# Expert stage: the first two U tiles without gate matrices take no fetched rows, the sixteen behind them 3.5 rows each

## The chip, the cores and the metric

One program on one core of a Trainium2 chip. The metric is the device time of one execution in microseconds (us). Five engines run side by side and meet only at semaphores: TensorE (PE, with its weight loads PEld), VectorE (DVE), ScalarE (ACT), GpSimd (POOL) and SyncE (SP), which here only issues DMAs. The core's 16 DMA engines carry the transfers that SP, ACT and POOL issue.

## The reference, cut to what matters

The program is two transformer blocks over 512 tokens of width 1024. The change lies in the expert layer of the first:

```python
def expert_block(args):                       # per block of 128 tokens
    xb, ib, gb = args                         # tokens, 128 expert numbers of each token, their gates
    u = expert_u[ib]
    h = jax.nn.gelu(jnp.einsum('lkd,ld->lk', u, xb), approximate=False)
    return jnp.einsum('lk,lkd->ld', gb * h, expert_v[ib])
```

There are 16,384 experts, each with a row of U and a row of V (1024 floats each); a token uses 128 of them.

## The kernel before, in words

The function `peer` computes the expert layer in two ways at once. For 384 of the 512 tokens it is dense: U is read in 64 tiles of 256 experts (1 MB each), PE multiplies each tile by the 384 tokens, ACT applies the Gelu, and the result h (0.39 MB a tile) is stored to HBM; a second pass reads it back, multiplies it by gate matrices, and multiplies the product by the 64 tiles of V. For the last 128 tokens (one token on each partition) it is sparse: for s = 0 to 127, POOL fetches one expert row for each token with an indirect DMA (128 rows of 4 KB, 0.524 MB; `fetch_u`, L1476), and DVE takes its dot product with the token (`dot`, L1608). This text calls that "row s" and "dot s".

The U tiles are numbered t = 0 to 63 and fall into three stretches:

- t = 0 to 21 run beside the choice of the experts.
- t = 22 to 45 (`A_END` to `B_END`) run beside the building of the gate matrices. Three dots stand in each tile's DVE work: dots 0 to 71 (`EARLY` = 72).
- t = 46 to 63 are the tiles without gate matrices. The remaining 56 dots (72 to 127) are spread over them. This is the stretch that the change touches.

In that stretch each engine has its own order, written out by hand:

- DVE, in its loop t: `low_u(t + 2)` (L1496: the low part of U tile t + 2, which PE needs), then that loop's dots, in order of s. At t = 60 and 61 a `weigh` stands between, at t = 62 and 63 a `low_v` (the low parts for the first two V tiles).
- PE, tile t: 48 matmuls (`hidden`, L42 to L44). It waits for the high and low part of tile t, and for the Gelu of tile t - 2 to have emptied the PSUM banks.
- ACT, loop t: `split_u(t + 2)` (L1333, the high part of tile t + 2; waits for that tile to have landed and for PE to have finished tile t - 1, a ring of three buffers), then two Gelus for tile t (L1339); the Gelus wait until the h of tile t - 2 has been stored.
- SP, loop t: the load of U tile t + 4 (L1249, waits for `low_u(t + 2)`, since it goes into the buffer that `low_u` read), up to t = 48 also what is left of the gate matrices' stores (1 MB pieces, two at t = 46 and one each at 47 and 48, L1264), at t = 57 and 58 the loads for the first two V tiles (`load_v`, 1.8 MB each), then the store of h of tile t (L1253).
- POOL: the fetches, in order of s. Rows 0 to 83 go round three buffers; row s is fetched when dot s - 3 is done. From row 84 on (`MORE`) there are five buffers, so row s waits for dot s - 5; the two new ones lie where the gate matrices were, and rows 87 and 88 wait only for those to be stored.

The spread over the 18 tiles, by `upto(s, steps, i)` = ceil(s * i / steps): 4 dots at t = 46, then 3 a tile, with a fourth at t = 55: dots 72 to 75 at t = 46, 76 to 78 at 47, 79 to 81 at 48, 82 to 84 at 49, 85 to 87 at 50, and so on; 107 to 109 at t = 57, 125 to 127 at t = 63.

```python
for t in range(B_END, NU):
    if t + AHEAD < NU:
        low_u(t + AHEAD, t + AHEAD)
    if t in (NU - 4, NU - 3):
        weigh(t - NU + 4, t - NU + 4, 16)
    if t in (NU - 2, NU - 1):
        low_v(t - NU + 2, t - NU + 2)
    for s in range(upto(NS - EARLY, NU - B_END, t - B_END), upto(NS - EARLY, NU - B_END, t - B_END + 1)):
        dot(EARLY + s)
```

After the last dot, DVE goes on with the V tiles from the third on.

Of the kernel before, what the change touches and what calls it, by code (L numbers as in the profile page):

```python
# [1113 lines left out]
def peer(nc, hh, hl, x, ident, drams, g_dram, h_dram, load, store, first_q):  # L1114
# [7 lines left out]
    NS, GU, GV, EACH, AHEAD, DRAWN = PEER_H * PEER_K, 3, 8, 3, 2, 2  # L1122
    rest = slice(TD, T)
    NU = NKEYS // UB
    A_END, B_END = 22, 22 + TD // PER
    BODY = 8
    EARLY, PARTS = (B_END - A_END) * EACH, 4
    MORE = EARLY + 4 * EACH

    def u_slot(s):  # L1130
        return s % GU if s < MORE else (s - MORE) % (GU + 2)

# [6 lines left out]
    def upto(s, steps, i):  # L1139
        return -(-s * i // steps)  # L1140

    with Phase(nc, "pe") as ph:
# [101 lines left out]
        with nc.Block() as block:  # L1244
# [248 lines left out]
            def _(dve):  # L1493
                def low_u(t, r):
                    dve.wait_ge(u_hi, t + 1)
                    dve.tensor_tensor(ul[r % RING][:], u_raw[r % 2], uh[r % RING][:].bitcast(F32), ALU.subtract).then_inc(u_lo, 1)  # L1496
# [108 lines left out]
                def dot(s):  # L1605
                    row = gu[u_slot(s)][:]
                    dve.wait_ge(gu_in[u_slot(s)], 16 * u_turn(s) + 16)
                    dve.scalar_tensor_tensor(row, row, 1.0, xs[:], ALU.mult, ALU.mult,  # L1608
                                             accum_out=dots[:, s:s + 1]).then_inc(dot_ok, 1)
# [27 lines left out]
                def weigh(t, r, count):  # L1637
                    dve.wait_ge(h_in[r], count)
                    dve.wait_ge(g_in[r], count)
                    w = hw[r][:].rearrange("p e (g t) -> p g e t", t=GT)  # L1640
                    dve.tensor_tensor(w, w, gate[r][:], ALU.mult).then_inc(w_ok, 1)

                def low_v(t, r):
                    dve.wait_ge(wv_hi, t + 1)
                    dve.tensor_tensor(wlo[r][:], hw[r][:], whi[r][:].bitcast(F32), ALU.subtract).then_inc(wv_lo, 1)
                    dve.wait_ge(v_hi, t + 1)
                    dve.tensor_tensor(vl[r][:], v_raw[r][:], vh[r][:].bitcast(F32), ALU.subtract).then_inc(v_lo, 1)  # L1647
# [5 lines that stand above are left out]
                        weigh(t - NU + 4, t - NU + 4, 16)  # L1653
                    if t in (NU - 2, NU - 1):
                        low_v(t - NU + 2, t - NU + 2)
                    for s in range(upto(NS - EARLY, NU - B_END, t - B_END), upto(NS - EARLY, NU - B_END, t - B_END + 1)):
                        dot(EARLY + s)
                dve.wait_ge(act_ok, 1)
                dve.tensor_tensor(gs[:], dots[:], gs[:], ALU.mult).then_inc(wts_ok, 1)
# [1290 lines left out]
def program(nc, a, out):  # L2950
# [8 lines left out]
    with ExitStack() as top:  # L2959
# [30 lines left out]
        with ExitStack() as moe:  # L2990
            x = sb("xu", [P, NT, D], F32, moe)
            peer(nc, hh, hl, x, ident, [a[n] for n in ("pq_w", "keys", "iota", "u_w", "v_w", "u_rows", "pre_gain0")], g_dram, h_dram, x1_dram, x2_dram, pe_first)
# [99 lines left out]
```

## Time and profile before

| | us |
|---|---|
| median of 3 runs | 3066.44 |
| lowest, highest | 3062.43, 3069.53 |
| the profiled execution's own time | 3068.61 |
| its span, first to last instruction | 3066.8 |
| mean granted TensorE clock | 0.967 |
| PE busy | 2833.7 (92%) |
| DVE busy | 1836.6 (60%) |
| ACT busy | 1205.0 (39%) |
| POOL busy | 661.1 (22%) |

Times in the rows below are counted from the span's start. A row of the timeline gives the start, the duration, the engine, the line of the kernel, the operation, what it writes and reads, and in brackets how long its engine had been idle before it and what ended that idle time. "issue" there means that nothing which the profile shows ended it. The granted clock is a share of full speed (1.00 is 2.4 GHz).

### The profile page before, as it was taken

The page shows a single profiled execution, that of the slowest core. Times are in us where ns is not written, and L with a number is a line of the kernel's source. Part 1 is how long each engine was busy: PE and PEld are TensorE (multiplying, and loading weights), DVE is VectorE, ACT ScalarE, POOL GpSimd, SP SyncE. Part 2 cuts the span into 40 slices and gives each one's busy share as a digit, 9 for nine tenths or more (in the row PEclk, how much of TensorE's full clock was granted, in tenths as well). Part 3 has the DMA queues.
Part 4 walks back from the last instruction along what each step waited for, and adds up shares of the span by engine and source line. Part 5 has one row for each costly group of instructions (what it writes and reads, how often), then busy time and mean ns, then how long its engine had stood idle before and what let it go on. Part 6 is the DMA issues. An engine that isn't in the chain of part 4 may idle for free. (4 is left out here: it accounts for less than half of the span.)

```text
span 3066.8 us, 39238 instructions
## 1 busy us (share of the span) xinstructions
PE 2833.7 (92%) x14634; PEld 2443.7 (80%) x14634; DVE 1836.6 (60%) x3338; ACT 1205.0 (39%) x2120; POOL 661.1 (22%) x401
## 2 busy tenths in 40 slices
PE   7989789999989999999999999799969979999998
PEld 6879458779889999998788888688757757788877
DVE  4434543359997888666788887635924544344442
ACT  3433552232326766432333333367434433222221
POOL 0012110003332333365232322043022320000000
PEclk9999899999999999999999999899989989999999
DMA  3201112333436888999999999567365431322222
GB/s 125 83 30 56 50 53 85 137 135 126 141 113 235 287 315 301 332 382 383 356 361 354 361 358 353 181 183 219 117 199 159 141 120 63 110 96 96 96 103 69
DMA packets 251468, 572.34 MB, mean 187 GB/s; under 512 B 43616, under 2 KB 152032, under 8 KB 222272
## 3 DMA queue, kind: packets, MB, share of 16 engines
q1 hardware_dynamic: 212160, 426.56, 41.5%
q0 software_dynamic: 36864, 134.23, 11.2%
q10 hardware_dynamic: 2304, 9.70, 0.9%
q8 instruction: 85, 1.39, 0.2%
q14 instruction: 55, 0.45, 0.0%
HBM read 486.38 MB, written 84.02 MB: 186 GB/s over the span
## 5 line engine op out<-in xcount | busy, mean ns | idle before, releaser
L42 PE MATMUL pe_ps<-hh,pe_uh 128*128 128x384 f32 x1024 | 351.3, 343 | 19.6 <-issue 16.8
L44 PE MATMUL pe_ps<-hh,pe_ul 128*128 128x384 f32 x1024 | 345.2, 337 | 0.0
L43 PE MATMUL pe_ps<-hl,pe_uh 128*128 128x384 f32 x1024 | 345.1, 337 | 0.0
L42 PE MATMUL pe_ps<-pe_vh,pe_whi 128*128 128x512 f32 x768 | 299.5, 390 | 3.4 <-DVE pe_vl L1647 3.4
L43 PE MATMUL pe_ps<-pe_vl,pe_whi 128*128 128x512 f32 x768 | 299.5, 390 | 0.0
L44 PE MATMUL pe_ps<-pe_vh,pe_wlo 128*128 128x512 f32 x768 | 299.4, 390 | 0.0
L1476 POOL DMA_INDIRECT pe_gu<-in_u_rows,pe_urow x128 | 199.3, 1557 | 309.3 <-DVE pe_gu L1608 283.3
L1484 POOL DMA_INDIRECT pe_gv<-in_v_w,pe_vrow x128 | 156.5, 1223 | 332.3 <-DVE pe_acc L1617 318.5
L42 PEld LDWEIGHTS pe_ps<-hh,pe_uh 128*128 128x128 f32 x1024 | 194.9, 190 | 21.9 <-issue 21.6
L1608 DVE SCALAR_TENSOR_TENSOR pe_gu<-pe_gu,pe_xs 128x1024 f32<-128x1024 f32 x128 | 155.1, 1220 | 88.7 <-DMA pe_gu<-in_u_rows,pe_urow 88.4
L43 PEld LDWEIGHTS pe_ps<-hl,pe_uh 128*128 128x128 f32 x1024 | 195.0, 190 | 0.3
L44 PEld LDWEIGHTS pe_ps<-hh,pe_ul 128*128 128x128 f32 x1024 | 194.4, 190 | 0.0
L1426 ACT ACTIVATE pe_whi<-pe_hw 128x768 fp32r<-128x768 f32 x64 | 54.2, 846 | 339.0 <-PE pe_ps L44 301.8
L1647 DVE TENSOR_TENSOR pe_vl<-pe_v_raw,pe_vh 128x2048 fp32r<-128x2048 f32 x64 | 146.7, 2292 | 54.5 <-ACT pe_vh L1428 54.5
L1496 DVE TENSOR_TENSOR pe_ul<-xu,pe_uh 128x2048 fp32r<-128x2048 f32 x64 | 157.3, 2461 | 25.3 <-ACT pe_uh L1333 25.3
L1333 ACT ACTIVATE pe_uh<-xu 128x2048 fp32r<-128x2048 f32 x64 | 122.4, 1912 | 126.9 <-DMA xu<-in_u_w 82.8
L42 PEld LDWEIGHTS pe_ps<-pe_vh,pe_whi 128*128 128x128 f32 x768 | 144.6, 188 | 34.3 <-issue 4.2
L44 PEld LDWEIGHTS pe_ps<-pe_vh,pe_wlo 128*128 128x128 f32 x768 | 144.6, 188 | 30.0
L43 PEld LDWEIGHTS pe_ps<-pe_vl,pe_whi 128*128 128x128 f32 x768 | 144.5, 188 | 29.9
L1617 DVE SCALAR_TENSOR_TENSOR pe_acc<-pe_gv,pe_gs,pe_acc 128x1024 f32<-128x1024 f32 x127 | 162.5, 1279 | 0.4
L1339 ACT ACTIVATE pe_hs<-pe_ps 128x384 f32<-128x384 f32 x128 | 60.7, 485 | 166.5 <-PE pe_ps L44 120.7
L1428 ACT ACTIVATE pe_vh<-pe_v_raw 128x2048 fp32r<-128x2048 f32 x64 | 121.8, 1903 | 2.6 <-DMA pe_v_raw<-in_v_w 2.6
(589 smaller groups left out, 6985.8 us busy)
## 6 DMA issues: line engine op xcount, KB each, us to landing
xu<-in_u_w SPq DMA_DIRECT2D x64, 1024.0 KB
pe_v_raw<-in_v_w SPq DMA_DIRECT2D x64, 1024.0 KB, 8.3
hidden_scratch<-pe_hs SPq DMA_DIRECT2D x64, 384.0 KB
gate_scratch<-pe_stage SPq DMA_DIRECT2D x24, 1024.0 KB, 10.9
pe_hw<-hidden_scratch SPq DMA_DIRECT2D x64, 384.0 KB
pe_gate<-gate_scratch SPq DMA_DIRECT2D x64, 384.0 KB
gf_raw<-in_gdn_w SPq DMA_DIRECT2D x16, 1024.0 KB, 7.2
gb_pk<-pk_scratch SPq DMA_DIRECT2D x64, 256.0 KB, 2.8
```

Of the source, the lines that this page charges most:

```text
L42: pe.matmul(out, lh, rh, start=start, stop=False)
L43: pe.matmul(out, lh, rl, start=False, stop=False)
L44: return pe.matmul(out, ll, rh, start=False, stop=stop)
L1333: act.activation(uh[r % RING][:], u_raw[r % 2], ACT.Copy).then_inc(u_hi, 1)
L1339: act.activation(hs[r % 2][:, e, :], ps[:, 2 * (r % 2) + e, 0:TD], ACT.Gelu).then_inc(gelu_ok, 1)
L1428: act.activation(vh[r][:], v_raw[r][:], ACT.Copy).then_inc(v_hi, 1)
L1476: pool.indirect_dma_start(gu[u_slot(s)][:], None, urows_dram, bass.IndirectOffsetOnAxis(urow[:, s:s + 1], 0)).then_inc(gu_in[u_slot(s)], 16)
L1484: pool.indirect_dma_start(gv[s % GV][:], None, vrows_dram, bass.IndirectOffsetOnAxis(vrow[:, s:s + 1], 0)).then_inc(gv_in[s % GV], 16)
L1496: dve.tensor_tensor(ul[r % RING][:], u_raw[r % 2], uh[r % RING][:].bitcast(F32), ALU.subtract).then_inc(u_lo, 1)
L1608: dve.scalar_tensor_tensor(row, row, 1.0, xs[:], ALU.mult, ALU.mult, accum_out=dots[:, s:s + 1]).then_inc(dot_ok, 1)
L1617: dve.scalar_tensor_tensor(acc[:], gv[s % GV][:], gs[:, s:s + 1], acc[:], ALU.mult, ALU.add).then_inc(acc_ok, 1)
L1647: dve.tensor_tensor(vl[r][:], v_raw[r][:], vh[r][:].bitcast(F32), ALU.subtract).then_inc(v_lo, 1)
```

## The change

A constant `HOLD = 2` is added. The 56 dots behind `EARLY` are spread over the last 16 of the 18 tiles instead of over all 18: none at t = 46 and 47, then 4 and 3 in turn. Dots 72 to 75 now stand at t = 48, 76 to 78 at 49, 79 to 82 at 50, 83 to 85 at 51, 86 to 89 at 52, and so on; 104 to 106 at t = 57, 121 to 124 at 62, 125 to 127 at 63. Nothing else is changed: the fetches keep their order, their buffers and their waits.

```diff
     MORE = EARLY + 4 * EACH
+    HOLD = 2
...
-                    for s in range(upto(NS - EARLY, NU - B_END, t - B_END), upto(NS - EARLY, NU - B_END, t - B_END + 1)):
+                    late = NU - B_END - HOLD
+                    for s in range(upto(NS - EARLY, late, max(t - B_END - HOLD, 0)), upto(NS - EARLY, late, max(t - B_END - HOLD + 1, 0))):
                         dot(EARLY + s)
```

## Rows read from the trace of the kernel before

**Rows 1.** Windows, tiles 46 to 63 and the V tiles: length, busy per engine, clock, DMA, GB/s

```profile
1268.00:1428.50 160.50, 150.26 (x845) 149.06 (x844) 105.26 (x128) 50.15 (x55) 83.65 (x54) 0.98 0.96 370
1428.50:1930.00 501.50, 498.10 (x2190) 411.74 (x2189) 400.51 (x313) 160.10 (x122) 156.52 (x128) 1.00 0.99 358
```

**Rows 2.** Timeline of PE: tile 46's first matmul, every gap, the first V matmul

```profile
1263.98 0.42 PE L42 MATMUL pe_ps<-hh,pe_uh 128*128 128x384 f32 x1
...
1298.73 0.41 PE L42 MATMUL pe_ps<-hh,pe_uh 128*128 128x384 f32 x1 [1.21 <-issue]
...
1312.15 0.66 PE L42 MATMUL pe_ps<-hh,pe_uh 128*128 128x384 f32 x1 [4.86 <-issue]
...
1323.59 0.41 PE L42 MATMUL pe_ps<-hh,pe_uh 128*128 128x384 f32 x1 [1.37 <-issue]
...
1409.84 0.41 PE L42 MATMUL pe_ps<-hh,pe_uh 128*128 128x384 f32 x1 [2.80 <-ACT pe_hs L1339]
...
1428.13 0.39 PE L42 MATMUL pe_ps<-pe_vh,pe_whi 128*128 128x512 f32 x1
```

**Rows 3.** Windows inside tiles 46 to 63, columns as in the first group

```profile
1268.00:1285.20 17.20, 17.20 (x101) 17.20 (x100) 9.16 (x10) 5.69 (x6) 6.30 (x5) 1.00 0.95 355
...
1312.10:1323.50 11.40, 10.07 (x48) 9.78 (x48) 5.69 (x8) 2.90 (x3) 7.20 (x6) 0.86 0.93 335
...
1329.20:1409.80 80.60, 77.83 (x450) 77.51 (x448) 58.02 (x72) 25.55 (x27) 47.35 (x32) 1.00 1.02 410
1409.80:1423.00 13.20, 13.16 (x67) 13.19 (x68) 9.51 (x10) 8.85 (x10) 5.26 (x4) 0.87 0.72 269
```

**Rows 4.** Timeline of DVE: dots 72, 75, 78, 81, 84, 115, 127; low_u(51), low_u(54)

```profile
1270.11 1.22 DVE L1608 SCALAR_TENSOR_TENSOR pe_gu<-pe_gu,pe_xs 128x1024 f32<-128x1024 f32 x1
...
1281.76 1.23 DVE L1608 SCALAR_TENSOR_TENSOR pe_gu<-pe_gu,pe_xs 128x1024 f32<-128x1024 f32 x1 [4.72 <-DMA pe_gu<-in_u_rows,pe_urow]
...
1295.19 1.23 DVE L1608 SCALAR_TENSOR_TENSOR pe_gu<-pe_gu,pe_xs 128x1024 f32<-128x1024 f32 x1 [5.86 <-DMA pe_gu<-in_u_rows,pe_urow]
...
1308.61 1.22 DVE L1608 SCALAR_TENSOR_TENSOR pe_gu<-pe_gu,pe_xs 128x1024 f32<-128x1024 f32 x1 [7.69 <-DMA pe_gu<-in_u_rows,pe_urow]
...
1309.76 2.29 DVE L1496 TENSOR_TENSOR pe_ul<-xu,pe_uh 128x2048 fp32r<-128x2048 f32 x1
...
1320.05 1.22 DVE L1608 SCALAR_TENSOR_TENSOR pe_gu<-pe_gu,pe_xs 128x1024 f32<-128x1024 f32 x1 [5.71 <-DMA pe_gu<-in_u_rows,pe_urow]
...
1333.90 2.29 DVE L1496 TENSOR_TENSOR pe_ul<-xu,pe_uh 128x2048 fp32r<-128x2048 f32 x1
...
1397.67 1.22 DVE L1608 SCALAR_TENSOR_TENSOR pe_gu<-pe_gu,pe_xs 128x1024 f32<-128x1024 f32 x1 [2.12 <-DMA pe_gu<-in_u_rows,pe_urow]
...
1434.66 1.23 DVE L1608 SCALAR_TENSOR_TENSOR pe_gu<-pe_gu,pe_xs 128x1024 f32<-128x1024 f32 x1 [2.62 <-DMA pe_gu<-in_u_rows,pe_urow]
```

**Rows 5.** Timeline of POOL: the fetches of rows 83 and 84

```profile
1302.03 0.94 POOL L1476 DMA_INDIRECT pe_gu<-in_u_rows,pe_urow  x1 [0.30 <-issue]
1310.12 2.75 POOL L1476 DMA_INDIRECT pe_gu<-in_u_rows,pe_urow  x1 [7.15 <-DVE pe_gu L1608]
```

**Rows 6.** Timeline of ACT: split_u(49), split_u(50), the Gelus of tiles 59 and 60

```profile
1273.69 1.92 ACT L1333 ACTIVATE pe_uh<-xu 128x2048 fp32r<-128x2048 f32 x1 [0.61 <-DMA xu<-in_u_w]
...
1281.30 1.91 ACT L1333 ACTIVATE pe_uh<-xu 128x2048 fp32r<-128x2048 f32 x1
...
1396.45 0.87 ACT L1339 ACTIVATE pe_hs<-pe_ps 128x384 f32<-128x384 f32 x2 [11.89 <-DMA hidden_scratch<-pe_hs]
...
1409.20 0.87 ACT L1339 ACTIVATE pe_hs<-pe_ps 128x384 f32<-128x384 f32 x2 [7.20 <-DMA hidden_scratch<-pe_hs]
```

**Rows 7.** Timeline of SP's queue: the stores of h of tiles 57 and 58

```profile
1376.84 0.95 SPq L1253 DMA_DIRECT2D hidden_scratch<-pe_hs  x1
...
1393.22 3.38 SPq L1253 DMA_DIRECT2D hidden_scratch<-pe_hs  x1
```

## The prediction, made before the changed kernel ran

> **What bounds the kernel now.** I read the windows by stage first, then PE's timeline for its gaps, then, for each gap, the engine whose work ends last before it. The V tiles behind the changed stretch are PE's own: busy 498.10 of 501.50 us, with the DMA engines at 0.99 of their time [rows 1]. So what the change is worth is by how much it moves the first V matmul, at 1428.13 [rows 2], provided DVE has the third V tile ready as it has now.
>
> Tile 46 starts at 1263.98 [rows 2]. Ten tiles without a gap lie between the starts at 1323.59 and 1409.84, less the 2.80 of idle at the end [rows 2]: 83.45 us, so 8.345 a tile, and 18 tiles would take 150.2. They take 1428.13 - 1263.98 = 164.15. The 13.9 lost are four gaps, 1.21, 4.86, 1.37 and 2.80, in all 10.24 [rows 2], and two stretches behind the longer gaps in which the granted clock averaged 0.86 and 0.87 instead of 1.00 [rows 3], part of them at the 1.2 GHz level: 0.14 x 11.4 = 1.6 and 0.13 x 13.2 = 1.7. Behind the gaps of 1.21 and 1.37 no such loss shows.
>
> The first three gaps, 7.44 plus 1.6 of clock, 9.0 in all, are the **front**. They end when DVE has done a low_u: low_u(51) runs from 1309.76 for 2.29, and PE starts tile 51 at 1312.15 [rows 2, 4]. DVE is late because it stood 7.69 before dot 81, waiting for its row [rows 4]. With three buffers, row s is fetched only after dot s - 3, so dots 72, 75, 78, 81, 84 form a chain of round trips, and their starts are 11.65, 13.43, 13.42 and 11.44 apart [rows 4]. The last has no gate store beside it. A loop of three dots therefore cannot be shorter than a round trip, and PE's tile is 8.345.
>
> The fourth gap, 2.80 plus 1.7 of clock, 4.5 in all, is the **back**. Tile 62 waits for the Gelu of tile 60, which waits 7.20 for the store of h of tile 58 [rows 2, 6]. That store was issued at 1393.22, behind both V loads, and the Gelu ran at 1409.20 [rows 6, 7]: 16.0 later. From 1329 to 1410 the DMA engines are full: share 1.02, 410 GB/s [rows 3]. The reader is to see two limits in one stretch: latency in front, bandwidth behind.
>
> **What the change removes.** Dots 72 to 78, seven of 1.22 [rows 4], and their waits leave DVE's loops 46 and 47. low_u(49) then needs only split_u(49), at 1273.69 for 1.92 [rows 6], and ends near 1278.0 instead of 1285.2 (dot 75 at 1281.76, its 1.2 and the 2.29). The loads of U behind it go out some 7 earlier. low_u(50) can't follow so far: split_u(50) waits for PE to finish tile 47, and runs at 1281.30 for 1.91 now [rows 6]; so low_u(50) ends at 1285.5. Tiles 46 to 50 are then safe: tile 50 is due at 1263.98 + 4 x 8.345 = 1297.4. The gap of 1.21 goes.
>
> **What it moves.** The chain of round trips does not get shorter, it starts later: dot 72 at 1285.5 instead of 1270.11. Rows 72 to 74 are fetched behind dots 69 to 71, as now; POOL then stands until dot 72 is done, at 1286.7. The first trip has one gate store beside it (the one at t = 48), so it lies between 11.44 and 13.43; I take 12.1, nearer to the 11.65 [rows 4]. The next ones have none: 11.44 each.
>
> - dot 75 at 1297.6; low_u(51) ends at 1301.1, due 1305.7: no gap.
> - dot 78 at 1309.0; low_u(52) ends at 1312.5, due 1314.0: no gap.
> - dot 81 at 1320.5, 82 behind it; low_u(53) ends near 1325.2, due 1322.4: PE waits 2.8.
> - dot 84 at 1331.9, 85 at 1333.1; low_u(54) ends at 1336.6, due 1325.2 + 8.345 = 1333.5: PE waits 3.1, and I add 1.6 of clock.
>
> So the front costs 7.5 instead of 9.0. Its gaps move from tiles 50 to 52 to tiles 53 and 54. The price of these four lines hangs on one thing, the round trip: at 10.4 each, the two gaps shrink to about nothing; at 13.4 each, they are 8 longer.
>
> The fetch's own part of that trip is read in rows: POOL's instruction takes 2.75 for row 84, which it starts while low_u(51) runs, and 0.94 for row 83 [rows 4, 5]. The Trainium skill, SBUF — State Buffer, "Who interferes with whom", says that a VectorE tensor_tensor with both inputs in SBUF contends only with GpSimd's reads, and infers that generating descriptors, which writes, is not held up. By that, 1.8 would come off each trip and the front would be free; here the 2.75 beside a tensor_tensor speaks against it, and the rows decide.
>
> **What is late next.** At the time when low_u(54) starts (1333.90 now [rows 4], 1334.3 then) the kernel before has done dots up to 90, the changed one up to 85. Five rows are owed, 5 x 0.524 MB. From dot 84 to dot 115 DVE now needs 1397.67 - 1320.05 = 77.6 for 31 dots, 2.50 each [rows 4]; a loop of 3.5 dots is then 8.75, more than PE's 8.345, where 3.11 dots were 7.8. So the lead over PE that DVE now builds before the V loads is not built. Dot 103 is 18 behind dot 85: low_u(59) ends at about 1333.1 + 45 + 3.5 = 1381.6, tile 59 is due at 1336.6 + 1.6 + 41.7 = 1379.9. PE waits 1.7.
>
> SP issues the V loads behind that low_u, and h of tile 57 behind them, some 2 later: 1383.6 instead of 1376.84. If it lands as late as now, 1396.45 - 1376.84 = 19.6 [rows 6, 7], at 1403.2, the Gelus of 0.87 free tile 61's banks at 1404.1; due 1398.3. The next store keeps its 12.75 behind it (1409.20 - 1396.45 [rows 6]), so tile 62 starts near 1416.8 instead of 1409.84. Two tiles more, with the clock's loss already inside that wait, give 1433.5: **5.3 later** than now. This is the upper bound of the likeliest case.
>
> The lower bound comes from bytes. When h of tile 58 is issued, the same U, V, h and gate bytes have gone out in both kernels, and the changed one has three rows fewer (106 instead of 109 at the end of loop 57): 1.57 MB at 410 GB/s [rows 3] are 3.8 us. With as much idle DMA time as now, tile 62 starts 3.8 **earlier**, and not more. I see no reason for less: the first two loops keep the DMA engines busy with U and gate stores, but the four round trips, 3.0 MB in 11.44 each, leave them part idle as before. I take the middle, +1.
>
> At the end DVE has ten dots behind low_u(63) instead of nine, 1.2 more; the wait of 2.62 before dot 127 [rows 4] and the 0.72 DMA share after 1409.8 [rows 3] cover it, and I count nothing. If that cover fails, the third V tile is 1.2 late, once.
>
> **The sum** against the profiled execution's own 3068.61: front -1.5, and the later waits +2.5 (so that the end moves by the +1 taken): 3069.6. That execution lies 2.17 above the median of the runs, so the runs should come out at 3067.4. What a measurement here can tell from no change is 0.2%, 6.1 us.
>
> **The rivals.**
>
> - *The front is free and stays free.* Without the gate stores and with U loaded ahead, the round trips shrink to 10 or less. Then all 9.0 are saved: 3059.6, in the runs 3057.4. For it: the two trips beside gate stores are 2 longer than that without. Against it: 11.44 is measured with hardly anything beside it but one U tile, one h and rows, and these remain; and the back has to come earlier by as much, though the bytes allow 3.8 unless the shorter trips fill the DMA. The Trainium skill, DMA: Bandwidth & Descriptors, "Anatomy of one DMA", gives 2.0 us plus bytes over 436 GB/s for one such transfer: 3.2 us as an estimate from that page of the Trainium skill, which would give this case; row 84 needed 1320.05 - 1312.87 = 7.2 after POOL was done [rows 4, 5].
> - *The owed rows meet the V loads* (slower). If the five owed rows stand ahead of h of tiles 57 and 58 in the DMA, 2.62 MB at 410 GB/s are 6.4, and a second drop of the clock costs 1.7: +8.1, 3076.7, in the runs 3074.5. It decides if low_u(59) ends after 1382. Against it: the queue of rows is never more than five deep.
> - *DVE is late for the V tiles.* The dots run past the end by two rows and the third V tile waits: +2 to +3, in the runs 3069. Against it: 0.72 of DMA share after 1409.8 leaves 3.7 us free.
>
> That the change does not do what it says is excluded: the slices give none at t = 46 and 47, 4 at 48, and end at 56.
>
> **How the numbers follow.** Likeliest, the gain in front given back behind: 0.47, its own range 3062.6 to 3071.7 in the runs (-3.8 to +5.3). Front free: 0.22. Owed rows: 0.23. Late for V: 0.08. So faster by over 0.2% 0.22, within 0.2% 0.55, slower 0.23. The range reaches from near the full gain, 3058.5, past the owed rows with a little more waiting, 3076.
>
> **What would show it.** In the changed profile: dot 72 starts near 1285.5; PE has no gap before tile 53; the starts of dots 75, 78, 81, 84 lie 11 to 12 apart; PE waits at tiles 53 and 54, 4 to 7 in all; the Gelus of tiles 59 and 60 wait for h longer than 11.89 or 7.20; the first V matmul lies within 1424 to 1434. I am wrong if the trips are 10 or less (then faster), or if the DMA share falls clearly below 1.0 between 1340 and 1400, since then bandwidth is not what takes the gain back.

## The result and the profile after

The changed kernel is **slower by 0.27%**: 3075.23 us median (7 runs) against 3066.44, ratio 1.0027 with a 95% interval of 1.0018 to 1.0037. By the ratio that is 8.3 us (the medians differ by 8.8), just over the 6.1 that the prediction called the least that a measurement here can tell. It lies inside the whole range, 3058.5 to 3076, but above the likeliest case's own, 3062.6 to 3071.7: nearest is the rival with the owed rows, 3074.5. The profiled execution took 3072.89, its span 3071.1.

PE's timeline of the changed kernel: the first matmul of tile 46, every gap up to the V tiles, and the gaps in the V tiles.

```profile
1259.38 0.42 PE L42 MATMUL pe_ps<-hh,pe_uh 128*128 128x384 f32 x1
...
1320.93 0.41 PE L42 MATMUL pe_ps<-hh,pe_uh 128*128 128x384 f32 x1 [3.05 <-issue]
...
1333.13 0.45 PE L42 MATMUL pe_ps<-hh,pe_uh 128*128 128x384 f32 x1 [3.64 <-issue]
...
1352.57 0.41 PE L42 MATMUL pe_ps<-hh,pe_uh 128*128 128x384 f32 x1 [0.97 <-issue]
...
1378.83 0.41 PE L42 MATMUL pe_ps<-hh,pe_uh 128*128 128x384 f32 x1 [1.03 <-issue]
...
1400.41 0.66 PE L42 MATMUL pe_ps<-hh,pe_uh 128*128 128x384 f32 x1 [4.69 <-ACT pe_hs L1340]
...
1413.86 0.41 PE L42 MATMUL pe_ps<-hh,pe_uh 128*128 128x384 f32 x1 [2.74 <-ACT pe_hs L1340]
...
1432.15 0.39 PE L42 MATMUL pe_ps<-pe_vh,pe_whi 128*128 128x512 f32 x1
...
1449.23 0.47 PE L42 MATMUL pe_ps<-pe_vh,pe_whi 128*128 128x512 f32 x1 [0.57 <-DVE pe_vl L1648]
...
1462.55 0.77 PE L42 MATMUL pe_ps<-pe_vh,pe_whi 128*128 128x512 f32 x1 [4.88 <-DVE pe_vl L1648]
```

Tile 46 starts 4.6 earlier than in [rows 2], which is a difference between two executions ahead of the change (in e6 and e12 below, which leave everything ahead of it as it was, it starts at 1259.05 and 1259.32). So everything below is counted from tile 46's first matmul. The **stretch** from there to the first V matmul is 172.77 us, against 164.15 before: 8.6 longer, and that is the whole of the loss: from the first V matmul to the end of the span the two take 1638.7 and 1639.0. The waits, counted by 8.345 a tile, stand at tiles 53 and 54, then 56, 59, 61 and 62. Their sum is 16.12 against 10.24. The rest is the clock, in windows of the changed kernel (columns as in [rows 1]):

```profile
1317.90:1333.10 15.20, 8.56 (x48) 8.27 (x48) 8.81 (x11) 3.27 (x4) 9.42 (x7) 1.00 0.81 284
1333.10:1345.00 11.90, 11.87 (x59) 11.90 (x60) 7.95 (x11) 1.98 (x2) 7.88 (x6) 0.86 0.97 351
...
1352.60:1400.40 47.80, 42.09 (x240) 41.50 (x241) 35.08 (x45) 10.93 (x12) 30.11 (x21) 0.98 0.99 378
1400.40:1413.90 13.50, 10.76 (x49) 10.47 (x49) 8.98 (x12) 2.83 (x4) 4.80 (x4) 0.83 1.03 416
1413.90:1427.00 13.10, 13.10 (x67) 13.10 (x68) 9.27 (x10) 8.87 (x10) 6.03 (x6) 0.87 0.79 286
```

0.14 x 11.9, 0.02 x 47.8, 0.17 x 13.5 and 0.13 x 13.1 are 6.6 us lost to the lower clock, an estimate made as the prediction made its 3.3 for the kernel before.

DVE's timeline of the changed kernel: dots 72, 75, 78 and 81, low_u(53), dots 84 and 85, low_u(54), and further on low_u(59).

```profile
1280.85 1.22 DVE L1609 SCALAR_TENSOR_TENSOR pe_gu<-pe_gu,pe_xs 128x1024 f32<-128x1024 f32 x1
...
1292.82 1.22 DVE L1609 SCALAR_TENSOR_TENSOR pe_gu<-pe_gu,pe_xs 128x1024 f32<-128x1024 f32 x1 [8.46 <-DMA pe_gu<-in_u_rows,pe_urow]
...
1304.44 1.23 DVE L1609 SCALAR_TENSOR_TENSOR pe_gu<-pe_gu,pe_xs 128x1024 f32<-128x1024 f32 x1 [5.89 <-DMA pe_gu<-in_u_rows,pe_urow]
...
1315.97 1.23 DVE L1609 SCALAR_TENSOR_TENSOR pe_gu<-pe_gu,pe_xs 128x1024 f32<-128x1024 f32 x1 [5.80 <-DMA pe_gu<-in_u_rows,pe_urow]
...
1318.54 2.29 DVE L1497 TENSOR_TENSOR pe_ul<-xu,pe_uh 128x2048 fp32r<-128x2048 f32 x1
...
1322.63 1.23 DVE L1609 SCALAR_TENSOR_TENSOR pe_gu<-pe_gu,pe_xs 128x1024 f32<-128x1024 f32 x1 [0.66 <-DMA pe_gu<-in_u_rows,pe_urow]
...
1329.59 1.23 DVE L1609 SCALAR_TENSOR_TENSOR pe_gu<-pe_gu,pe_xs 128x1024 f32<-128x1024 f32 x1 [5.73 <-DMA pe_gu<-in_u_rows,pe_urow]
...
1330.74 2.29 DVE L1497 TENSOR_TENSOR pe_ul<-xu,pe_uh 128x2048 fp32r<-128x2048 f32 x1
...
1376.44 2.29 DVE L1497 TENSOR_TENSOR pe_ul<-xu,pe_uh 128x2048 fp32r<-128x2048 f32 x1
```

Dot 72 starts 21.5 after tile 46 (it was foreseen at 1285.5 - 1264.0 = 21.5). Dots 72, 75, 78 and 81 lie 11.97, 11.62 and 11.53 apart; before it was 11.65, 13.43 and 13.42 [rows 4]. Dot 84 comes only 6.66 behind dot 81 (11.44 before). What holds low_u(54) up is dot 85, 12.20 behind dot 82, which ran at 1317.39. For the five buffers do not free rows 84 to 86 at once: these still wait for dots 81 to 83, and only from row 89 on is it the dot five earlier. low_u(53) ends at 1320.83 and PE starts tile 53 at 1320.93; low_u(54) ends at 1333.03 and PE starts tile 54 at 1333.13.

What the chain leaves unused is seen in the last two columns of the windows, DMA share and GB/s. These are windows from 0 to 21, 21 to 70 and 70 to 136 us behind tile 46's start, first of the kernel before:

```profile
1263.98:1284.98 21.00, 21.00 (x124) 21.00 (x123) 12.39 (x13) 8.09 (x8) 8.02 (x5) 1.00 0.91 344
1284.98:1333.98 49.00, 41.56 (x229) 40.69 (x228) 26.82 (x36) 12.15 (x14) 26.10 (x17) 0.97 0.93 342
1333.98:1399.98 66.00, 66.00 (x383) 66.00 (x382) 47.90 (x59) 20.24 (x21) 40.76 (x27) 1.00 1.02 408
```

and of the changed kernel:

```profile
1259.38:1280.38 21.00, 21.00 (x124) 21.00 (x123) 9.68 (x6) 8.10 (x8) 2.75 (x1) 1.00 0.91 353
1280.38:1329.38 49.00, 45.95 (x265) 45.45 (x263) 22.49 (x30) 12.38 (x14) 22.12 (x15) 1.00 0.81 300
1329.38:1395.38 66.00, 60.36 (x337) 59.70 (x336) 48.56 (x60) 18.77 (x19) 40.49 (x26) 0.97 0.97 368
```

Length times rate gives 50.9 MB in the first 136 us before, and 46.4 MB after. The first window is as full as before, with one row fetch in it instead of five (POOL's instructions). The second drops to a DMA share of 0.81, and even the third is not full. 4.5 MB at 408 GB/s are 11 us, an estimate, and more than the 8.6 that were lost.

How the lateness reaches the end is seen at the load of the first V tile, which SP issues behind low_u(59). First the kernel before, then the changed one with its stores of h of tiles 57 and 58 and the Gelus of tiles 59 and 60:

```profile
1376.22 0.58 SPq L1288 DMA_DIRECT2D pe_v_raw<-in_v_w  x1
```

```profile
1380.15 0.89 SPq L1289 DMA_DIRECT2D pe_v_raw<-in_v_w  x1
1381.08 0.65 SPq L1254 DMA_DIRECT2D hidden_scratch<-pe_hs  x1
...
1396.82 3.19 SPq L1254 DMA_DIRECT2D hidden_scratch<-pe_hs  x1
...
1399.77 0.87 ACT L1340 ACTIVATE pe_hs<-pe_ps 128x384 f32<-128x384 f32 x2 [11.28 <-DMA hidden_scratch<-pe_hs]
...
1413.22 0.87 ACT L1340 ACTIVATE pe_hs<-pe_ps 128x384 f32<-128x384 f32 x2 [7.84 <-DMA hidden_scratch<-pe_hs]
```

Behind tile 46's start that load goes out at 112.2 before and at 120.8 now, 8.5 later; from it to the first V matmul the two kernels take 51.9 and 52.0. So the end follows the V load, and the V load follows DVE's dots.

### The profile page after: what moved, and what is told of

Same layout as the page of the kernel before. It is cut to its first block and busy times, and to the rows that moved or that the text cites. A ratio compares the mean times of both kernels' runs of the same rounds, so it can differ in the third digit from the quotient of the medians.

```text
span 3071.1 us, 39238 instructions
## 1 busy us (share of the span) xinstructions
PE 2831.2 (92%) x14634; PEld 2440.9 (79%) x14634; DVE 1836.5 (60%) x3338; ACT 1205.5 (39%) x2120; POOL 661.2 (22%) x401
```

## The experiments

Twelve kernels ran, each beside the kernel before on the same chip. Ratios are to that kernel's runs; the stretch comes from each one's profiled execution.

| run | ratio (95% interval) | stretch, us | waits of PE in the stretch, at tile |
|---|---|---|---|
| kernel before | 1 | 164.15 | 1.21 (50), 4.86 (51), 1.37 (52), 2.80 (62) |
| changed kernel | 1.0027 (1.0018 to 1.0037) | 172.77 | 3.05 (53), 3.64 (54), 0.97 (56), 1.03 (59), 4.69 (61), 2.74 (62) |
| e1 five buffers early | 1.0003 (0.9994 to 1.0012) | 162.48 | 0.44 (59), 1.46 (61), 7.22 (62) |
| e2 h before the V loads | 1.0029 (1.0019 to 1.0039) | 171.85 | 2.64 (53), 3.57 (54), 1.05 (56), 2.24 (58), 2.40 (62), 3.87 (63) |
| e3 one tile held free | 1.0013 (1.0003 to 1.0022) | 165.24 | 2.47 (52), 4.08 (53), 5.41 (62) |
| e4 three dots first | 0.9990 (0.9981 to 0.9999) | 162.59 | 2.98 (53), 0.84 (61), 5.64 (62) |
| e5 = e1 and e2 | 1.0000 (0.9991 to 1.0009) | 159.93 | 0.49 (59), 1.45 (61), 0.95 (62), 4.63 (63) |
| e6 before, half U late | 0.9978 (0.9970 to 0.9987) | 157.14 | 3.95 (51) |
| e7 changed, half U late | 1.0007 (0.9998 to 1.0016) | 165.05 | 2.85 (53), 1.82 (54), 0.23 (61), 5.60 (62) |
| e8 = e1, half U late | 0.9980 (0.9972 to 0.9989) | 155.29 | 3.63 (62) |
| e9 three first, five buffers | 0.9986 (0.9976 to 0.9996) | 158.45 | 5.78 (62) |
| e10 = e8, h first | 0.9973 (0.9963 to 0.9982) | 152.69 | 1.70 (61), 0.65 (63) |
| e11 = e9, V loads early | 0.9981 (0.9970 to 0.9992) | 159.84 | 0.50 (55), 6.15 (56) |
| e12 before, V loads early | 1.0004 (0.9995 to 1.0013) | 165.72 | 4.28 (51), 1.34 (52), 2.18 (55), 4.22 (56) |

Each stretch is read from a single execution, and executions differ: up to tile 52 the kernel before, e6 and e12 run the same instructions, and their front waits are 7.44, 3.95 and 5.62, with tile 53 started 68.0, 65.6 and 66.0 behind tile 46. Differences of two or three us between two stretches tell nothing by themselves.

### The chain through three buffers

```diff
-    MORE = EARLY + 4 * EACH
+    MORE = EARLY + GU
```

> The changed kernel, but the five buffers for fetched rows begin at row 75 instead of row 84; rows 78 and 79, the first in the two new buffers, still wait for the gate matrices' stores. Same bytes, same dots in the same loops. Theory 1, round trips: the loss comes from the chain of fetches through three buffers, which starts later; with five buffers the waits of PE at tiles 53 and 54 (3.05 and 3.64 in the changed kernel) go, no rows are owed when the V loads come, and the wait at tiles 61 and 62 (4.69 and 2.74) falls to the 2.80 of before or under it. Stretch from tile 46 to the first V matmul 155 to 164 us instead of 172.8, time 0 to 9 us under the kernel before. Theory 2, bandwidth: 56 rows in 16 tiles are too many bytes beside the V loads, wherever the buffers are; the waits at tiles 53 and 54 go but come back at 57 to 62, stretch 170 to 175, time 6 to 10 over the kernel before.

The waits at 53 and 54 are gone, the stretch is 10.3 shorter, and the time is that of the kernel before. Nothing but the number of buffers differs, so the loss is the chain's: theory 2 fails in the form in which it was put. From 21 to 70 us behind tile 46's start the DMA share is now 0.94, where the changed kernel had 0.81. But theory 1 expected the back at 2.80 or under, and it is 1.46 at tile 61 and 7.22 at tile 62, with the clock at 0.85 in the 15 us that end with that wait and at 0.86 behind it:

```profile
1390.00:1405.00 15.00, 7.78 (x46) 7.49 (x44) 10.43 (x16) 2.60 (x3) 9.50 (x7) 0.85 1.04 417
1405.00:1425.00 20.00, 20.00 (x100) 19.87 (x101) 14.63 (x19) 9.90 (x12) 8.29 (x7) 0.86 0.81 290
```

Of a front made free by 9.0, most is handed back at tiles 61 and 62: against the kernel before the stretch is only 1.7 shorter.

### The order in SP's queue

```diff
+                    keep_h(t, t)
                     if t in (NU - 7, NU - 6):
                         load_v(t - NU + 7, t - NU + 7, 0)
-                    keep_h(t, t)
```

> The changed kernel, but in SP's loops 57 and 58 the store of h stands ahead of the V tile's loads instead of behind them. Theory 3, order in SP's queue: the waits at tiles 61 and 62 are only because the store stands behind 1.8 MB of V loads; both go with their clock loss, about 11 us, and the time is 3 under to 1 over the kernel before. Theories 1 and 2: the DMA engines are full there, so the wait moves to the loads of U tiles 62 and 63, which come behind the V loads; the Gelu of tile 59 no longer waits, low_u(62) or low_u(63) does; the gain is 0 to 5, the time 3 to 8 over the kernel before. The waits at tiles 53 and 54 stay in either case.

Theory 3 falls: 1.0029 is 9 over the kernel before, even a little more than theories 1 and 2 allowed. The Gelus of tiles 59 and 60 no longer wait, and what stands behind the V loads now, U tiles 62 and 63, does. ACT's timeline of e2, the two split_u:

```profile
1403.14 1.92 ACT L1334 ACTIVATE pe_uh<-xu 128x2048 fp32r<-128x2048 f32 x1 [13.65 <-DMA xu<-in_u_w]
...
1417.16 1.91 ACT L1334 ACTIVATE pe_uh<-xu 128x2048 fp32r<-128x2048 f32 x1 [10.94 <-DMA xu<-in_u_w]
```

The waits are 2.40 and 3.87 at tiles 62 and 63 instead of 4.69 and 2.74 at 61 and 62. Both edits together:

> The edits of the two runs before, five buffers from row 75 and the store of h ahead of the V loads, together in the changed kernel. Theory 1: the front is free by the buffers, and DVE's lead covers the V loads; nothing is left for the order to gain, or the 4.5 of the back: 5 to 13 under the kernel before. Theory 2: 4 to 9 over the kernel before. Theory 3: 3 under to 2 over, all of it from the order.

The stretch is 159.93, yet the time equals e1's; in its profile PE waits 3.17 and 4.69 in the V tiles (0.22 and 4.08 in e1). Theories 1 and 2 missed the time. It lies in theory 3's band, but not for theory 3's reason: e1, without the new order, has the same time. Theory 1's gain did not come, and the order added nothing.

### When the chain starts

```diff
+                    if t == B_END:
+                        for s in range(GU):
+                            dot(EARLY + s)
                     late = NU - B_END - HOLD
-                    for s in range(upto(NS - EARLY, ...
-                        dot(EARLY + s)
+                    for s in range(upto(NS - EARLY - GU, ...
+                        dot(EARLY + GU + s)
```

> The changed kernel, but dots 72 to 74, whose rows are fetched by then, stand at tile 46; tile 47 has none, and the other 53 are spread over the last 16 tiles (4, 3, 3, 4 and so on, 3.3 each). Theory 1, round trips: the chain starts some 10 us earlier, rows 75 to 77 are there at tile 48; the waits at tiles 53 and 54 go, or one of under 2 stays; time 4 under to 2 over the kernel before. Theory 2, bandwidth: three rows fewer behind tile 47 are 1.57 MB, 3.8 us at 410 GB/s; time 4 to 5 over the kernel before, with the waits at 61 and 62 at 4 and more.

Three dots moved, and the changed kernel's loss of 8.3 becomes a gain of 3: theory 1's side, though one wait of 2.98 stays at tile 53 where it allowed under 2, and the 5.64 at tile 62 are of the size that theory 2 named. These dots send POOL for rows 75 to 77 at once, while the gate stores run; the changed kernel leaves POOL idle for 18.27 us there. The other direction, one tile held free instead of two:

```diff
-    HOLD = 2
+    HOLD = 1
```

> The change with one tile held free instead of two: 56 dots over the last 17 tiles, 3.29 each (4, 3, 3, 4 and so on). Theory 1: the chain of round trips starts one tile, 8 us, later than before and one earlier than in the changed kernel; two waits in front, at tiles 52 to 53, 5 to 7 in all, two or three dots owed behind them; stretch 166 to 170, time 2 to 6 over the kernel before, between the two. If only the two V-side rows or the 3.5 dots a loop did the harm: no loss, within 2 of the kernel before.

1.0013, about 4 us: inside what theory 1 expected for the time, and the front's two waits are where and as large as it put them. The stretch, 165.2, is under its 166. The two steps of `HOLD` look unequal there, 1.1 and 7.5, but 1.1 is less than what single executions differ by.

### Bytes

```diff
-                    sp.dma_start(u_raw[r % 2], u_dram[t]).then_inc(u_in[r % 2], 16)
+                    part = slice(0, KD // 2 if t >= 56 else KD)
+                    sp.dma_start(u_raw[r % 2][:, part, :], u_dram[t][:, part, :]).then_inc(u_in[r % 2], 16)
```

in the kernel before, in the changed kernel and in e1:

> The kernel before, but of the last eight U tiles (56 to 63) only the first half of the 1024 input columns is loaded; the other half keeps what an older tile left there, so the dense part of those experts is computed from wrong weights. That is 4.2 MB less, about 10 us of the DMA engines at 410 GB/s, all of it behind the front. If the front's loss is latency and the back's is bandwidth, as theory 1 now has it with bandwidth as a cap behind it: front as before (9.0), back (4.5) gone, stretch from tile 46 to the first V matmul 158 to 161 us instead of 164.2, time 3 to 6 under the kernel before. If bytes set the whole stretch: 8 to 10 under.

> The changed kernel with the same halved loads of U tiles 56 to 63. Theory 1: the waits at tiles 53 and 54 stay (3.05 and 3.64, 1.7 of clock), those from 56 on go; stretch 158 to 162 instead of 172.8, time within 2 of the kernel before's with the same halved loads. Theory 2, bytes alone set it: the loss over the kernel before shrinks in proportion to the bytes only, stretch 162 to 165. If the rest of the loss were the order of the loops and not the DMA engines: stretch 168 or more.

> The changed kernel with five buffers from row 75 (as in the first run) and the halved loads of U tiles 56 to 63. If its gain in front was eaten by the DMA engines behind it (7.22 of wait at tile 62 in the first run): no wait of PE over 1, stretch 150 to 154, time 9 to 13 under the kernel before. If another limit stands behind (DVE's own work, ACT's order): stretch 158 or more, time 0 to 5 under.

The three stretches fall by 7.0, 7.7 and 7.2, for 4.2 MB (of e6's 7.0, about 3.5 are front waits that were already less before the first halved load). So the two causes add: by the medians of the runs the changed kernel with the bytes cut is 8.5 slower than the kernel before with the same cut (8.8 without it), and five buffers win back 7.0 of it. Each expectation has a miss. e6 lost its back, but gained 7 in time where 3 to 6 were expected. e7 went against theory 1: it allowed 2 over e6, and 5.60 stays at tile 62; its stretch, 165.05, is theory 2's, whose bytes alone e8 then excludes, with the same bytes and 9.8 less. The trace shows what theory 1 had left out: PE reaches tile 61 at 132.2 behind tile 46 in e6 and e7 alike, but the first V load goes out at 107.3 in e6 and at 114.3 in e7, since the chain made low_u(59) late. And e8 is 6 faster, not 9 to 13: 3.63 at tile 62, and 4.68 before a V tile.

> The run with five buffers from row 75 and the halved loads of U tiles 56 to 63 (half of the input columns of these tiles are left out), and the store of h ahead of the V loads in loops 57 and 58. In that run 3.63 of wait were left at tile 62, behind the store that stands behind the V loads. If bytes and order hold the back together: the wait goes, stretch 150 to 153 instead of 155.3, time 1 to 4 under that run's. If the bytes alone hold it: the wait comes back at the U tiles behind the V loads, stretch within 1 of 155.3.

The wait of 3.63 at tile 62 goes, 1.70 and 0.65 come at tiles 61 and 63, and the stretch is 152.7, 2.5 over 18 bare tiles. That is the expectation for a back held by bytes and by the order behind the V loads together. The run times do not show it: the intervals of e8 and e10 overlap.

### Moving the V loads, and what is gained

```diff
-    MORE = EARLY + 4 * EACH
+    MORE = EARLY + 2 * GU
```

on top of e4:

> Nothing left out: dots 72 to 74 at tile 46 and the rest over the last 16 tiles, as in the third run (3 under the kernel before), and five buffers from row 78 instead of 84. Its one front wait (2.98 at tile 53) should go; if the DMA engines cap the stretch, the wait at tile 62 (5.64) grows by about as much, and the time stays within 2 of the third run's, 2 to 6 under the kernel before. Without that cap it would be 6 to 9 under.

```profile
1260.02:1281.02 21.00, 21.00 (x124) 21.00 (x123) 13.10 (x12) 8.10 (x8) 8.11 (x4) 1.00 0.93 356
1281.02:1330.02 49.00, 49.00 (x285) 49.00 (x284) 30.98 (x40) 15.51 (x17) 26.13 (x18) 1.00 0.99 389
1330.02:1396.02 66.00, 63.62 (x366) 63.00 (x364) 47.50 (x60) 19.13 (x19) 38.81 (x26) 1.00 1.02 403
```

The same windows of e9: 0.99 where the changed kernel had 0.81, 53.1 MB in the first 136 us, no wait before tile 62. It is 4 faster than the kernel before, within 2 of e4, as expected with a cap. But the wait at tile 62, which the cap was to lengthen by some 3, stays at 5.78 (e4: 5.64), and the stretch is 4.1 shorter; a cap by the DMA engines is not shown here. Then the V loads at loops 51 and 52 instead of 57 and 58:

```diff
-                    if t in (NU - 7, NU - 6):
-                        load_v(t - NU + 7, t - NU + 7, 0)
+                    if t in (B_END + 5, B_END + 6):
+                        load_v(t - B_END - 5, t - B_END - 5, 0)
```

> Nothing left out: dots 72 to 74 at tile 46, five buffers from row 78 (the fourth run of the second set, 158.5 from tile 46 to the first V matmul), and the loads for the first two V tiles at loops 51 and 52 instead of 57 and 58, where the DMA engines still have idle time. If the back is the burst of V loads at a full DMA: the wait of 5.78 at tile 62 falls under 2 with its clock loss, stretch 151 to 155, time 6 to 10 under the kernel before. If the total of bytes caps the stretch: the wait moves to tiles 54 to 58 or stays, stretch 157 to 160, time 2 to 5 under.

> The kernel before with the V loads at loops 51 and 52. Burst: the back's 4.5 goes, the front's 9.0 stays; stretch 158 to 161, time 2 to 5 under the kernel before. Bytes: no change, within 2.

In both the wait moves with the loads, from tile 62 to 56 (in e12 to 55 and 56), and does not shrink: 6.15 at tile 56 against 5.78, and 6.40 in all against 2.80. By the expectations this is the side of bytes: tiles 54 to 58, a stretch of 159.84 where 157 to 160 was put, and e12 within 2 of the kernel before (e11's time, 6 under, lies between the two bands). "The back's 4.5 goes" was wrong. The traces say more: from the issue of the first V load to the second Gelu that waits for a store of h it takes 33.2 us in e9 and 33.9 in e11, 33.0 in the kernel before and 32.6 in e12, wherever the loads stand, and behind the early loads no wait is left at tile 62. So the wait belongs to the two V loads in two neighbouring loops, not to the bytes that have added up by the end of the stretch. e11 is the fastest of the kernels that leave nothing out, 0.9981, about 6 us; its interval overlaps e9's, so the early V loads themselves are not shown to gain.

## Why the prediction was right, and where it was off

**The front** held line by line up to tile 53. No wait before it; 2.8 foreseen and 3.05 measured there, on round trips of 11.5 to 12.0. At tile 54 the size is right, 3.1 foreseen and 3.64 measured, but the path is not: dot 84 was foreseen 11.44 behind dot 81 with dot 85 right behind it, and came after 6.66, while dot 85 needed 12.20 from dot 82. That the two errors nearly cancel is luck. e1 and e4 show that the chain through three buffers causes it: more buffers, or an earlier start, and most or all of it goes.

**What is late next** held too: a wait near tile 59 (1.7 foreseen, 1.03 measured, and 0.97 at 56), then at tile 61 (5.8 foreseen, 4.69 measured) and at 62 (by its sums 4.4, measured 2.74). The hand chain gave an end 5.3 later; it is 8.6 later. Half of the missing 3.3 is the clock: I took the back's loss as "already inside that wait", but from tile 62 to the first V matmul 18.29 passed, as before, and not two bare tiles of 8.345. The other half is low_u(59), which on the clock of [rows 2] ended at 1383.3 and not at 1381.6. The first V matmul lies at 1436.7 on that clock, outside the 1424 to 1434 that were to show the likeliest case.

**The step that failed** is the term of +1, the middle between the chain's +5.3 and a bytes bound of -3.8. The bound supposed "as much idle DMA time as now", with the words "I see no reason for less". The reason was in the argument itself. Before, the gate stores ran beside the first round trips; now the stores run without rows, and then the trips without stores. In the first two loops the stores did fill the DMA engines (353 GB/s against 344), as I said; but in the next 49 us they moved 300 against 342, not "as before", and rows not fetched there were fetched later, up to and beside the V loads. The bound was true and far away; the chain was the estimate, and should have been taken at its own value. The prediction's own sign against itself, a DMA share "clearly below 1.0 between 1340 and 1400", came in faintly: 0.97 and 370 GB/s in these 60 us on the clock of [rows 2], against 1.02 and 408 before. The DMA engines were not quite full there, and what held PE was how late the V loads were issued.

**The rivals.** "Owed rows" put the price at +8.1 and named the point, low_u(59) after 1382. It ended at 1378.73, which is 1383.3 on the clock of [rows 2], and +8.6 came. It had 0.23, the case with +1 had 0.47. That its price fits so well is luck in part: its 6.4 was for rows that stand ahead of the stores of h in the DMA engines, but from SP's store of h to the Gelu that waits for it 18.7 and 16.4 us passed for tiles 57 and 58, against 19.6 and 16.0 before. The stores were not held up longer; they were issued 8.8 and 8.2 later behind tile 46's start. Its second drop of the clock did come.

"The front is free" needed trips of 10 or less; the trips that PE waited for took 11.5 to 12.2. The page of the Trainium skill that would have given it (DMA: Bandwidth & Descriptors, "Anatomy of one DMA") leads to 3.2 us for a row's transfer, as an estimate. POOL's timeline of the changed kernel, the fetches of rows 78 and 84:

```profile
1294.32 2.74 POOL L1477 DMA_INDIRECT pe_gu<-in_u_rows,pe_urow  x1 [7.82 <-DVE pe_gu L1609]
...
1317.48 1.95 POOL L1477 DMA_INDIRECT pe_gu<-in_u_rows,pe_urow  x1 [5.26 <-DVE pe_gu L1609]
```

Row 78 landed 7.4 after POOL was done with it (1294.32 + 2.74 to dot 78 at 1304.44), beside a U load and a store of h. Row 84 took 3.2 (1317.48 + 1.95 to dot 84 at 1322.63): from 1317.5 to 1319.4 the DMA share was 0.04, and the next U load went out only at 1320.85. So this one row agrees with the estimate, and rows that share the DMA engines took over twice that.

The last rival, DVE late for the V tiles, came in small: 0.57 and 4.88 of wait there, against 0.69 and 2.71.

## What to carry to other kernels

When consumers are moved later, ask first what their buffers were waiting for: a ring of few buffers turns "less work here" into "no transfers here", and what was not fetched in the idle time has to be fetched where the DMA engines are nearly full. When a chain of rows and a bytes bound disagree, the bound tells only what cannot happen; take the chain. And a burst of large loads moves its wait with it: reordering the queue or shifting the burst changed who waited (e2, e11, e12), while consuming what had already been fetched, three dots at tile 46, turned a loss of 8 us into a gain of 3 (e4).

## What the runs showed of the hardware

An issue on SP can itself take long. In the changed kernel SP's instruction for the first V tile took 0.89 us and the one for the second, 8.7 us later, 7.98 (1388.80 to 1396.78), and the store of h behind it waited that long. In e11 it was the U load behind the V loads:

```profile
1326.67 3.92 SPq L1289 DMA_DIRECT2D pe_v_raw<-in_v_w  x1
1330.64 0.49 SPq L1254 DMA_DIRECT2D hidden_scratch<-pe_hs  x1
1331.17 7.18 SPq L1250 DMA_DIRECT2D xu<-in_u_w  x1
1338.39 1.21 SPq L1254 DMA_DIRECT2D hidden_scratch<-pe_hs  x1
```

The U loads of the loops next to it took 0.33 or 0.34.

The wait of 3.05 at tile 53 left the granted clock at 1.00; the wait of 3.64 one tile later was followed by 0.86. The length of a wait alone did not tell what it cost.
